# Two-pass token mixer beside the expert gathers of a hybrid GLA/RetNet + PEER decoder layer

## Chip, cores and metric

One NeuronCore of a Trainium2 chip runs the kernel. The metric is the device time of one execution in microseconds, as the median of several runs.

## What is computed

One decoder layer on 1,024 tokens of width 1,024 in float32, with 16 meta tokens ahead of them. All of it is one launch.

```python
h = concat([pad(48), meta(16), x(1024)])                     # 17 chunks of 64 rows
# token mixers: one input projection, two head groups, one output projection
proj = rmsnorm(h, g1) @ w_in            # gq gk gv gg ga | rq rk rv rg
o_gla = silu(gg) * head_rmsnorm(gla_chunked(q, k, v, log_sigmoid(ga @ w2 + b) / 16))
o_ret = silu(rg) * head_layernorm(retention_chunked(rope(rq), rope(rk), rv))
h = h + concat([o_gla, o_ret]) @ w_out
# PEER: for each token 8 heads x 16 experts out of 16,384
s = (rmsnorm(h, g2) @ w_q) . subkeys;  two top-16, 256 sums, top-16 of them -> idx, softmax g
h = h + sum_k g_k * gelu(u[idx_k] . xn) * v[idx_k]           # rows of 1024 from two tables
out = rmsnorm(h, gf)[:, 64:]
```

Both recurrences carry a state from chunk to chunk: S (gated linear attention, GLA) and R (retention). Nothing else ties the two groups together before the output projection. For PEER 128 slots per token are gathered; u and v lie side by side in one table, so a slot is a row of 8 KB for each of 128 tokens.

## The kernel before

The rows are cut into tiles of 128: tile 0 of the mixer holds the meta tokens (`meta=True`), tiles 1 to 8 the real ones. PEER counts its tiles from 0 to 7. Two blocks follow each other, and all engines meet between them.

**`mixer_phase`** keeps all of `w_in` (12.6 MB) in SBUF and runs `tile(t)` nine times: 0, 1 and 8 unrolled, 2 to 7 in a loop. A tile on TensorE is, in this order: gate rank (L233), projections of 512 columns each (L171, 8 matrix products), gate (L243), the cumulative sums (L256 to L259), transposes of q and k (L275, L279), transposes of the next tile's rows (L181), scores (L194, L198), state updates (L295, L299) and outputs (L212 to L220). ScalarE evicts PSUM and does Exp, Ln, Silu and Sqrt, each of which may need a table load. VectorE applies decays, rotary embedding and masks, updates the states (L513 to L526) and ends with `finish` (L423): mean, norm, gain and gate. SP stores a finished tile to `mixed_dram` (L141). At its end the block loads `w_out` and projects tile 1 (L326).

**`peer_phase`** first loads `w_q` and the subkeys, which TensorE transposes (L805), makes the queries (L771), scores (L783) and the first of four parts of the routing of tile 0 (`route`, L944: top-16 by MAX8, FIND_INDEX8, MATCH_REPLACE8; `publish` writes the indices, L1040). Then `tile(t)` runs for each of eight tiles. A tile has 128 slots, one after the other on every engine:

- GpSimd gathers row n into `rows[n % 8]` (L723) when TensorE has finished with the row eight slots earlier (`row_free`).
- VectorE multiplies the u half with the tile's rows and sums to one number per token (L1089), after `row_in`.
- ScalarE does Gelu (L898), times the softmax weight (L900), and scales a folded identity by it (L904): `diag[n % 4]`.
- TensorE adds diag x v half into two PSUM banks (L821) and signals `row_free`.

The next tile's work is written by hand between these slots, with the slot of each piece listed in `STEADY` and `FIRST`: transposes and output projection (`mix`, `out`), residual, norm, queries, scores and 57 search steps (one per slot from 52 on). In tile 0 the three other parts of its own routing stand in slots 3 to 51 as well. At a tile's start VectorE adds the sums of the tile before (L1061) before TensorE may begin the new one. All engines execute in order; a `wait_ge` holds back all that stands behind it on that engine.

```python
with pe.Fori(2, TILES) as t:      # mixer_phase
    tile(t)
tile(TILES, final=True)
...
tile(0, first=True)               # peer_phase
with pe.Fori(1, TILES - 1) as t:
    tile(t)
tile(TILES - 1, last=True)
```

Of the kernel before, what the change touches and what calls it, by code (L numbers as in the profile page):

```python
# [25 lines left out]
IN_WIDTH = 3088  # L38
W_PARTS = [(GA, RV), (GQK, GV), (GV, GG), (RV, RG), (GG, GA), (RG, IN_WIDTH)]

# [8 lines left out]
C_ID, C_ONE, C_EPS, C_IOTA, C_FOLD, C_END = 0, 128, 129, 130, 146, 210  # L49
M_TRI, M_REV, M_MASK, M_DMAT, M_XI, M_ZETA, M_GAM, M_IND, M_END = 0, 128, 256, 384, 896, 1152, 1156, 1158, 1160  # L50
ROPE_W = 96


def mixer_phase(nc, block, io, shared, sem):


    cst = shared["cst"]
    ident = cst[:, C_ID:C_ID + P]
    with ExitStack() as ctx:
        def sb(name, shape, dt=F32):  # L60
            return ctx.enter_context(nc.sbuf_tensor(name, shape, dt))

        def ps(name):
            return ctx.enter_context(nc.psum_tensor(name, [P, BANK], F32))

        h_all = shared["tiles"]
        w_in = sb("w_in_sb", [P, KC, IN_WIDTH])
        mix = sb("mix_sb", [P, M_END])
        rope = sb("rope_sb", [P, TILES + 1, ROPE_W])
        gain1 = sb("gain1", [P, D])  # L70
        xn = sb("xn", [P, D])
        xT = sb("xT", [P, KC, P])
        junk = sb("junk", [P, D], mybir.dt.bfloat16)
        stat = sb("stat", [P, 4])
        gaT = sb("gaT", [RANK + 1, P])
        w2b = sb("w2b", [RANK + 1, HEADS * DK])
        absz = sb("absz", [P, 256])
        log_a = sb("log_a", [P, 256])
        decay = sb("decay", [P, 3, 256])
        a_last = sb("a_last", [P, PAIRS, 2])  # L80
        gqk = sb("gqk", [P, 512])
        gqkk = sb("gqkk", [P, 3, 256])
        gT = sb("gT", [P, PAIRS, P])
        gqs = sb("gqs", [P, PAIRS, 2, P])
        ropeA = sb("ropeA", [P, 512])
        rqk = sb("rqk", [P, 512])
        kz = sb("kz", [P, 256])
        rT = sb("rT", [P, 2 * PAIRS, P])
        rqx = sb("rqx", [P, PAIRS, P])
        att_g = sb("att_g", [P, HEADS, P])  # L90
        att_r = sb("att_r", [P, HEADS, P])
        v_g = sb("v_g", [P, 512])
        v_r = sb("v_r", [P, 512])
        gate = sb("gate", [P, D])
        S_prev = sb("S_prev", [P, PAIRS, 256])
        S_mid = sb("S_mid", [P, PAIRS, 256])
        R_prev = sb("R_prev", [P, PAIRS, 256])
        sq = sb("sq", [P, 512])
        sq2 = sb("sq2", [P, D])
        hstat = sb("hstat", [P, 32])  # L100
        hg = sb("hg", [P, 3, DV])

        o_sb = sb("o_sb", [P, 2, PAIRS, 2, DV])
        o_g = o_sb[:, 0].rearrange("p a e d -> p (a e d)")
        o_r = o_sb[:, 1].rearrange("p a e d -> p (a e d)")

        pa = shared["banks"] + [ps(f"pa{i}") for i in range(2, 8)]
        pT = [pa[2], pa[3]]


        @block.sync
        def _(sp):

            sp.wait_ge(sem["pad_zeroed"], 1)
            sp.dma_start(h_all[P - NMETA:P, 0, :], io["meta_tokens"][:, :]).then_inc(sem["x0_in"], 16)
            sp.dma_start(cst[:], io["cst"][:, :]).then_inc(sem["cst_in"], 16)
            sp.dma_start(gain1[:], io["norm1_gain"][0:1, :].to_broadcast([P, D])).then_inc(sem["gain1_in"], 16)

            def columns(i):
# [14 lines left out]
            for i in range(3, len(W_PARTS)):  # L134
                columns(i)
# [429 lines left out]

class Ahead:  # L570

# [646 lines left out]
```

## Time and profile before

| | |
|---|---|
| median of 3 runs | 3254.75 us (3253.73 to 3266.41) |
| profiled execution | 3252.32 us |
| its span | 3250.5 us |
| mean granted TensorE clock | 0.817 |
| busy: TensorE, VectorE, ScalarE, GpSimd | 75%, 59%, 35%, 39% of the span |
| HBM read, written | 1115.60 MB, 8.39 MB |
| chain that ended last | DMA 49%, TensorE 13%, issue 9%, VectorE 6%, ScalarE 4%, GpSimd 2% |

The span is cut into 40 slices of 81 us on the profile's page. DMA moves 6 to 26 GB/s in slices 3 to 6 and 390 to 420 GB/s from slice 9 on. A window of the trace gives, for each engine, the busy time and the number of instructions in it, then the granted clock as a share of full speed, the DMA engines' busy share and the rate. A timeline row gives the start, the duration, the engine, the line, what is written and read, and in brackets how long the engine was idle before it and who released it. Matrix products in float32 are recorded twice.

### The profile page before, as it was taken

Reading aid. Unit: us, or ns where it says so; the run is one execution under the profiler, and the core shown is the slowest. Engines: PE = TensorE matmul, PEld = TensorE weight load, DVE = VectorE, ACT = ScalarE, POOL = GpSimd, SP = SyncE. Lnnn points to the kernel's source line nnn. Section 1 sums busy time; section 2 is a strip of 40 time slices with the busy share of each in tenths; the row PEclk is TensorE's granted clock in tenths of the full one; section 3 lists DMA queues with packets and bytes.
Section 4 is the critical chain, followed back from the end, with each engine's and each line's share of the span. In section 5 each row is a group of like instructions: output and inputs, shape, how many; then the busy total and the mean of one; then the engine's idle time right before and its main releaser. Section 6 shows DMA issues by size and latency. Waiting matters only on the chain.

```text
span 3250.5 us, 42584 instructions
## 1 busy us (share of the span) xinstructions
PE 2423.6 (75%) x12718; PEld 909.1 (28%) x12718; DVE 1922.8 (59%) x4599; ACT 1144.2 (35%) x3512; POOL 1279.8 (39%) x1095
## 2 busy tenths in 40 slices
PE   7999998778667766876577658765786678666666
PEld 4555554424113311331134112411241124111111
DVE  1233232687855885588557855785578556865444
ACT  2233231343344333333333334334333343333333
POOL 0000000454544444444444444454444444555553
PEclk9999998889679867896789678967896689667666
DMA  6000003899999999999999999999999999999997
GB/s 231 7 6 13 6 26 138 330 419 418 419 418 418 418 414 395 412 418 415 394 417 418 413 394 415 419 416 391 415 419 416 395 411 419 416 403 415 420 419 319
DMA packets 166417, 1127.01 MB, mean 347 GB/s; under 512 B 17345, under 2 KB 17490, under 8 KB 35090
## 3 DMA queue, kind: packets, MB, share of 16 engines
q0 software_dynamic: 147552, 1074.00, 80.6%
q1 hardware_dynamic: 18610, 50.05, 4.0%
q8 instruction: 105, 1.72, 0.2%
q14 instruction: 150, 1.23, 0.1%
HBM read 1115.60 MB, written 8.39 MB: 346 GB/s over the span
## 4 chain that ended last, share of the span: by engine, by line
DMA 49%; PE 13%; issue 9%; DVE 6%; ACT 4%; POOL 2%; POOLq 0%; DVEq 0%; ACTq 0%; SPq 0%
DMA rows<-in_peer_uv,idx_cur 49%; PE o_ps L821 9%; DVE rows L1089 3%; PE bank L750 2%; POOL rows L723 2%; PE bank L771 1%; ACT diag L904 1%; ACT coef L900 1%; ACT acts L898 1%; DVE h_ring L1061 1%; DVE topi L961 1%; DVE s_ps L966 0%; DVE pos L991 0%; DVE cand L996 0%; ACT L898 0%
## 5 line engine op out<-in xcount | busy, mean ns | idle before, releaser
L821 PE MATMUL o_ps<-rows,diag 64*64 64x512 f32 x8192 | 1485.3, 811 | 776.9 <-ACT diag L904 732.9
L723 POOL DMA_INDIRECT rows<-in_peer_uv,idx_cur x1024 | 1243.8, 1215 | 1326.4 <-PE o_ps L821 1076.6
L1089 DVE SCALAR_TENSOR_TENSOR rows<-rows,xn_cur 128x1024 f32<-128x1024 f32 x1024 | 1252.0, 1224 | 842.7 <-DMA rows<-in_peer_uv,idx_cur 841.2
L821 PEld LDWEIGHTS o_ps<-rows,diag 64*64 64x64 f32 x8192 | 291.6, 162 | 1848.9 <-issue 1835.6
L898 ACT ACTIVATE acts<-dots 128x1 f32<-128x1 f32 x1024 | 207.4, 203 | 1528.7 <-DVE rows L1089 1493.6
L904 ACT ACTIVATE diag<-cst_sb,coef 128x64 f32<-128x64 f32 x1024 | 356.0, 348 | 96.8 <-ACT coef L900 1.9
L171 PE MATMUL bank<-w_in_sb,xT 128*128 128x512 f32 (+1 forms) x832 | 363.7, 594 | 1.7 <-DMA w_in_sb<-in_w_in 1.7
L900 ACT ACTIVATE coef<-acts,g_cur 128x1 f32<-128x1 f32 x1024 | 301.5, 294 | 33.2
L716 POOL COPY idx_cur<-idx_next 128x16 uint32<-128x16 uint32 x64 | 34.0, 531 | 615.7 <-DVE idx_next L1040 588.1
L771 PEld LDWEIGHTS bank<-xT_b,w_q 128*128 128x128 f32 x2048 | 244.8, 197 | 96.0 <-issue 94.4
L771 PE MATMUL bank<-xT_b,w_q 128*128 128x128 f32 x2048 | 266.7, 286 | 0.8 <-ACT xT_b L859 0.8
L171 PEld LDWEIGHTS bank<-w_in_sb,xT 128*128 128x128 f32 x832 | 158.9, 194 | 184.5 <-issue 180.1
L750 PE MATMUL bank<-tiles,xT_b 128*128 128x512 f32 x224 | 118.3, 653 | 0.0
L1089 DVE DVE_READ_ACCUMULATOR rows<-rows,xn_cur 128x1 f32 x1024 | 84.4, 82 | 0.0
L961 DVE FIND_INDEX8 topi<-top,s_ps 128x8 uint32<-128x128 f32 x256 | 69.5, 290 | 0.0
L956 DVE MAX8 top<-s_ps 128x8 f32<-128x128 f32 x256 | 56.8, 284 | 16.2 <-PE s_ps L783 16.1
L750 PEld LDWEIGHTS bank<-tiles,xT_b 128*128 128x128 f32 x224 | 40.5, 201 | 80.5 <-issue 79.1
L1022 DVE TENSOR_TENSOR hot<-hot,topf 128x256 f32<-128x256 f32 x128 | 49.0, 424 | 6.7
L991 DVE FIND_INDEX8 pos<-best,cand 128x8 uint32<-128x256 f32 x128 | 52.0, 419 | 0.0
L493 DVE COPY gqs<-pa 128x128 f32<-128x128 f32 x16 | 3.9, 286 | 80.5 <-PE pa L275 80.5
L986 DVE MAX8 best<-cand 128x8 f32<-128x256 f32 x128 | 47.9, 416 | 0.2
L521 DVE SCALAR_TENSOR_TENSOR S_prev<-S_mid,a_last,pa 128x256 f32<-128x256 f32 x18 | 7.8, 477 | 63.3 <-PE pa L220 63.2
(159 smaller groups left out, 1214.5 us busy)
## 6 DMA issues: line engine op xcount, KB each, us to landing
rows<-in_peer_uv,idx_cur POOLq DMA_INDIRECT x1024, 15.1
w_in_sb<-in_w_in SPq DMA_DIRECT2D x5, 2048.0 KB, 17.0
w_q<-in_peer_w_q SPq DMA_DIRECT2D x4, 2048.0 KB, 16.7
mixed_dram<-tiles SPq DMA_DIRECT2D x8, 512.0 KB, 2.6
tiles<-in_w_out SPq DMA_DIRECT2D x4, 1024.0 KB, 8.0
h_ring<-in_x SPq DMA_DIRECT2D x8, 512.0 KB, 8.5
out_dram<-h_ring SPq DMA_DIRECT2D x8, 512.0 KB, 8.2
tiles<-in_x SPq DMA_DIRECT2D x1, 3584.0 KB, 24.5
```

The costliest lines, as they stand in the source:

```text
L171: last = nc.tensor.matmul(bank[:, skip:BANK], src[:, k, :], w[:, k, col + skip:col + BANK], start=(k == 0), stop=(k == KC - 1))
L723: pool.indirect_dma_start(out=rows[:, n % RR, :], out_offset=None, in_=io["peer_uv"], in_offset=bass.IndirectOffsetOnAxis(ap=idx_cur[:, n: ...
L750: last = nc.tensor.matmul(q_ps[half][:], xT[:, k, :], w_out[:, k, BANK * half:BANK * (half + 1)], start=(k == 0), stop=(k == KC - 1))
L771: last = nc.tensor.matmul(q_ps[g % 2][:, P * (n % 4):P * (n % 4 + 1)], w_q[:, k, P * n:P * (n + 1)], xT[:, k, :], start=(k == 0), stop=(k ...
L821: product = nc.tensor.matmul(o_ps[r][HALF * i:HALF * (i + 1), :], diag[toks, n % DR, :], rows[toks, n % RR, D + BANK * i:D + BANK * (i + 1 ...
L898: A(acts[:, one], dots[:, one], ACT.Gelu).then_inc(sem["gelu"], 1)
L900: A(coef[:, one], acts[:, one], ACT.Copy, scale=g_cur[:, one]).then_inc(sem["coef"], 1)
L904: A(diag[:, n % DR, :], fold, ACT.Copy, scale=coef[:, one]).then_inc(sem["diag"], 1)
L956: last = V.max(top[:, n, eight], sub[n])
L961: last = V.max_index(topi[:, n, eight], top[:, n, eight], sub[n])
L991: last = V.max_index(pos3[:, h, eight], best[:, h, eight], sums[h])
L1089: V.scalar_tensor_tensor(rows[:, n % RR, 0:D], rows[:, n % RR, 0:D], 1.0, xn_cur[:], ALU.mult, ALU.mult, accum_out=dots[:, n:n + 1]).then_ ...
```

## The change

The two blocks become one program (`program`), and the SBUF is laid out by hand (`layout`): what is used at different times shares addresses.

- **In front** stay mixer tiles 0 (meta), 1 and 2 (`EARLY = 2`), each as two generators, `gla(t)` of 16 steps and `ret(t)` of 13, drawn in the order of `HEAD_ORDER`. The output projection, queries and scores of PEER tile 0 come between mixer tiles 1 and 2; its whole routing, all four parts, stands on VectorE between the steps of mixer tile 2, three search steps to one mixer step. The early weights of retention lie in `rows`, so gathers 0 to 5 of tile 0 wait for `rg_ps` and later ones for the end of mixer tile 2 (`mixed_r`).
- **Tile 0 of PEER** carries the GLA steps of mixer tiles 3 to 8: 16 steps in slots 0 to 15 and 80 in slots 60 to 126. The transposed rows go to `rows_T_dram` for later.
- **Tile 1** carries the retention steps of the same tiles: 13 in slots 0 to 12, 65 in slots 60 to 121. The retention weights are loaded again, and the rows come back from `rows_T_dram`.
- For tiles 0 to 2 of PEER, `w_out`, `w_q` and the subkeys do not fit. They are **streamed** through three buffers of 0.5 MB (`load_chunk`), 26 chunks per tile; from tile 3 on they are resident, loaded at the end of tile 1 and the start of tile 2. Scores are copied to SBUF (`copy_scores`) so that the mixer may use their banks.
- Weights come from the host in the order of their use, subkeys already transposed; the gain of the first norm is applied when VectorE evicts the transposed rows (`copy_xT`).
- Tiles 2 to 6 run in a loop with `STEADY` as before, tile 7 last.

The core of the diff:

```diff
+EARLY = 2
+CHUNKS, CHUNK_BUFS = KC + HC + 2, 3
+GLA_STEPS, RET_STEPS = 16, 13
+HEAD_ORDER = "gggrrggggrrggg" "rrr" "ggrgrgrgrgrr"
...
-FIRST = Ahead(mix=19, out=range(23, 31), residual=(32, 36), root=37, norm=41, rows=42, query=range(46, 78, 2),
-              score=range(56, 88, 8), search=range(62, 120), per_slot=1, exp=116, publish=120)
+PAUSED = dict(mix=18, out=range(21, 29), residual=(30, 31), root=32, norm=35, rows=36, query=range(39, 55),
+              score=range(56, 60), search=range(60, 118), exp=115, publish=120, streamed=True)
+GLA_SLOTS = {**spread(GLA_STEPS, range(0, 16)), **spread(GLA_STEPS * 5, range(60, 127))}
+RET_SLOTS = {**spread(RET_STEPS, range(0, 13)), **spread(RET_STEPS * 5, range(60, 122))}
...
     @block.gpsimd
+        def gather(t, n, first=False):
+            if first and n < RR:
+                pool.wait_ge(sem["rg_ps"], EARLY)
+                if n >= 6:
+                    pool.wait_ge(sem["mixed_r"], EARLY)
...
     @block.tensor
+        def gla(t, resumed=0):
+            for k in range(KC):                                                        # step 1
+                last = mm(gates_ps[0:RANK, 0:P], m["wga"][:, k, :], xT[:, k, :], start=(k == 0), stop=(k == KC - 1))
+            last.then_inc(sem["ga_ps"], 1)
+            yield
...
+            pe.wait_ge(sem["gaT"], t + 1)                                              # step 4
+            mm(gates_ps[:, P:P + 256], gaT[:, :], w2b[:, :], start=True, stop=True).then_inc(sem["z_ps"], 1)
+            yield
...
+        def tile(t, at=None, mixing=None, first=False):
+            for n in range(SLOTS):
+                if at is not None:
+                    ahead(t + 1, n, at)
+                    if mixing is not None:
+                        for _ in range(at.mixing.get(n, 0)):
+                            next(mixing)
+                pe.wait_ge(sem["diag"], t * SLOTS + n + 1)
+                if n == 0 and not first:
+                    pe.wait_ge(sem["summed"], 2 * t)
...
+        tile(0, WITH_GLA, chain(gla(3), gla(4, resumed=2), *(gla(t) for t in range(5, TILES + 1))), first=True)
+        pe.wait_ge(sem["S_new"], TILES + 1)
+        tile(1, WITH_RET, chain(ret(3), ret(4, resumed=3), *(ret(t) for t in range(5, TILES + 1))))
...
+        with pe.Fori(EARLY, TILES - 1) as t:
+            tile(t, STEADY)
+        tile(TILES - 1)
...
     @block.scalar                                                                     # gla, steps 4 and 7
+            act.wait_ge(sem["z_ps"], t + 1)
+            A(log_a[:], gates_ps[:, P:P + 256], ACT.Abs).then_inc(sem["absz"], 1)
+            act.wait_ge(sem["absz"], 3 * t + 1)
+            A(log_a[:], log_a[:], ACT.Exp, scale=-1.0).then_inc(sem["absz"], 1)
+            act.wait_ge(sem["absz"], 3 * t + 2)
+            A(log_a[:], log_a[:], ACT.Ln, bias=cst[:, C_ONE:C_ONE + 1]).then_inc(sem["absz"], 1)
+            yield
...
+                A(diag[:, n % DR, :], fold, ACT.Copy, scale=coef[:, one]).then_inc(sem["diag"], 1)
...
+                    if mixing is not None:
+                        for _ in range(at.mixing.get(n, 0)):
+                            next(mixing)
...
     @block.vector                                                                     # gla, step 4
+            dve.wait_ge(sem["absz"], 3 * t + 3)
+            V.scalar_tensor_tensor(log_a[:], gates_ps[:, P:P + 256], 0.0, log_a[:], ALU.min, ALU.subtract).then_inc(sem["log_a"], 1)
+            yield
...
+                if n in at.search:
+                    next(routing, None)
...
+                if mixing is not None:
+                    for _ in range(at.mixing.get(n, 0)):
+                        next(mixing)
...
     @block.sync
+        def load_chunk(T, c):
+            if c >= CHUNK_BUFS:
+                name, count = chunk_read(T, c - CHUNK_BUFS)
+                sp.wait_ge(sem[name], count)
...
+            sp.dma_start(chunk(c), source).then_inc(sem["chunk_in"][c % CHUNK_BUFS], 16)
```

The steps of `gla` by number, TensorE / ScalarE / VectorE: 1 gate rank / evict, square of the next row / -; 2, 3 q and k projection in halves / root of the row, evict / reciprocal (3); 4 gate / Abs, Exp, Ln / log decay; 5, 6 v projection / scale the next row (5), evict (6) / -; 7 cumulative sums / four Exp / decays onto q and k; 8, 9 gate projection / Silu (9) / -; 10 transposes / evict / gqs; 11 row transposes / - / evict with gain; 12 scores / - / mask; 13 chunk states / - / S_mid; 14 outputs / evict / S_prev; 15 - / square / sum; 16 - / Sqrt / norm, gain and gate. Of `ret`: 1 to 6 three projections in halves, with rotary embedding (2), evict (4) and Silu (6); 7 transposes / evict / decay; 8 scores / - / mask; 9 chunk state; 10 outputs / evict / R_prev; 11 - / square / mean and centring; 12 - / Sqrt / sum; 13 - / - / norm, gain, bias and gate.

## Rows read from the trace of the kernel before

**Rows 1.** Windows of the span: busy time of each engine, PEclk, DMA share, GB/s.
```profile
120.00:540.00 420.00, 415.34 (x1497) 221.42 (x1496) 128.70 (x267) 125.63 (x210) 0.00 (x0) 0.99 0.05 21
...
1260.00:1592.00 332.00, 234.65 (x1360) 79.03 (x1360) 221.53 (x536) 122.49 (x405) 155.35 (x137) 0.80 1.01 410
...
1296.00:1318.00 22.00, 22.00 (x93) 6.56 (x96) 10.89 (x19) 7.40 (x27) 7.35 (x7) 0.98 1.01 419
...
1460.00:1500.00 40.00, 27.29 (x128) 4.92 (x128) 34.30 (x96) 13.02 (x46) 19.55 (x18) 0.66 1.01 417
```
**Rows 2.** Timeline of TensorE in the mixer: start, duration, engine, line, what, count.
```profile
117.39 1.92 PE L233 MATMUL pa<-xT,w_in_sb 128*16 128x128 f32 x16
...
469.65 1.92 PE L233 MATMUL pa<-xT,w_in_sb 128*16 128x128 f32 x16
471.50 7.13 PE L171 MATMUL bank<-w_in_sb,xT 128*128 128x512 f32 x16
...
479.19 14.00 PE L171 MATMUL bank<-w_in_sb,xT 128*128 128x512 f32 x32
493.03 0.59 PE L256 MATMUL pa<-log_a,mix_sb 128*128 128x256 f32 x2
...
519.96 0.46 PE L212 MATMUL pa<-v_g,att_g 128*128 128x128 f32 x2 [0.42 <-DVE S_mid L513]
...
524.16 0.49 PE L219 MATMUL pa<-v_r,att_r 128*128 128x128 f32 x2
```
**Rows 3.** Timeline of VectorE from the first search to the first dot.
```profile
573.79 0.89 DVE L956 MAX8 top<-s_ps 128x8 f32<-128x128 f32 x4 [16.11 <-PE s_ps L783]
...
590.85 0.19 DVE L1040 SCALAR_TENSOR_TENSOR idx_next<-cand 128x32 uint32<-128x32 f32 x1
...
602.01 1.23 DVE L1089 SCALAR_TENSOR_TENSOR rows<-rows,xn_cur 128x1024 f32<-128x1024 f32 x1
```
**Rows 4.** Timeline of SP's DMA issues.
```profile
128.06 352.85 SPq L141 DMA_DIRECT2D mixed_dram<-tiles  x7
...
926.64 0.35 SPq L671 DMA_DIRECT2D xn_next<-mixed_dram  x1
```
**Rows 5.** The page's DMA issues: count, KB each, median us to landing.
```profile
mixed_dram<-tiles SPq DMA_DIRECT2D x8, 512.0 KB, 2.6
...
xn_next<-mixed_dram SPq DMA_DIRECT2D x7, 512.0 KB, 9.1
```
**Rows 6.** Timeline of TensorE between the mixer and the first slot.
```profile
531.10 16.23 PE L326 MATMUL bank<-tiles,xT 128*128 128x512 f32 x32 [0.69 <-ACT xT L389]
...
560.49 10.17 PE L771 MATMUL bank<-xT_b,w_q 128*128 128x128 f32 x64 [0.78 <-ACT xT_b L859]
...
582.19 7.31 PE L771 MATMUL bank<-xT_b,w_q 128*128 128x128 f32 x64
```
**Rows 7.** Timeline of TensorE where the output projection stands between slots.
```profile
1293.07 3.78 PE L750 MATMUL bank<-tiles,xT_b 128*128 128x512 f32 x4
1296.78 1.09 PE L821 MATMUL o_ps<-rows,diag 64*64 64x512 f32 x8
...
1297.80 1.98 PE L750 MATMUL bank<-tiles,xT_b 128*128 128x512 f32 x4
```
**Rows 8.** Timeline of all engines in one slot of tile 2.
```profile
1325.97 1.23 DVE L1089 SCALAR_TENSOR_TENSOR rows<-rows,xn_cur 128x1024 f32<-128x1024 f32 x1 [1.25 <-DMA rows<-in_peer_uv,idx_cur]
...
1328.36 1.99 PE L821 MATMUL o_ps<-rows,diag 64*64 64x512 f32 x8 [1.40 <-ACT diag L904]
```
**Rows 9.** Timeline of all engines at the gate of a mixer tile.
```profile
420.59 0.38 ACT L355 ACTIVATE absz<-pa 128x256 f32<-128x256 f32 x1
420.99 1.28 ACT L357 ACT_TABLE_LOAD   x1
...
424.55 0.42 DVE L460 SCALAR_TENSOR_TENSOR log_a<-pa,absz 128x256 f32<-128x256 f32 x1 [2.90 <-ACT absz L359]
```
**Rows 10.** Timeline of TensorE at the start of tile 2.
```profile
1265.02 1.99 PE L821 MATMUL o_ps<-rows,diag 64*64 64x512 f32 x8 [6.68 <-DVE h_ring L1061]
```

More of the change, by code:

```diff
@@ L570, with __init__ @@
 class Ahead:
-    def __init__(self, mix, out, residual, root, norm, rows, query, score, search, per_slot, exp, publish):
+    def __init__(self, mix, out, residual, root, norm, rows, query, score, search, exp, publish, streamed=False, mixing=()):
         self.mix, self.root, self.norm, self.rows, self.exp, self.publish = mix, root, norm, rows, exp, publish
@@ L1008, in route @@
-                step.done(V.tensor_scalar(pos2[:, PW:2 * PW], pos[:, slots], 15, None, ALU.bitwise_and))
-                step.wait(dve)
-                step.done(V.tensor_copy(posf, pos2))
+                    for n in four:
+                        last = V.match_replace(sub[n % 4], top[:, n, eight], sub[n % 4], LOWEST)
+                step.done(last)
+                yield
+                step.wait(dve)
+            heads_ = range(HP * part, HP * (part + 1))
+            slots = slice(PW * part, PW * (part + 1))
@@ new lines, in route @@
+            yield
+            step.wait(dve)
+            sums = [cand[:, 256 * h:256 * (h + 1)] for h in range(PH)]
+            pos3 = pos[:].rearrange("p (h k) -> p h k", k=TOPK)
+            for half in range(2):
+                eight = slice(8 * half, 8 * half + 8)
+                for h in heads_:
+                    last = V.max(best[:, h, eight], sums[h])
+                step.done(last)
+                yield
+                step.wait(dve)
+                for h in heads_:
+                    last = V.max_index(pos3[:, h, eight], best[:, h, eight], sums[h])
+                step.done(last)
+                if half == 0:
+                    step.wait(dve)
+                    for h in heads_:
+                        last = V.match_replace(sums[h], best[:, h, eight], sums[h], LOWEST)
+                    step.done(last)
+                yield
+                step.wait(dve)
@@ new lines, in route @@
+            step.wait(dve)
+            step.done(V.tensor_copy(posf, pos2))
+            step.wait(dve)
+            yield
+            iota = cst[:, C_IOTA:C_IOTA + TOPK].unsqueeze(1).to_broadcast([P, PW, TOPK])
+            f4 = topf[:].rearrange("p (h c) k -> p h c k", c=SIDES)
+            hot3 = hot[:].rearrange("p (n a) -> p n a", a=TOPK)
+            for c in range(SIDES):
+                place = posf[:, PW * c:PW * (c + 1)].unsqueeze(2).to_broadcast([P, PW, TOPK])
+                step.done(V.tensor_tensor(hot3, place, iota, ALU.is_equal))
@@ new lines, in _ @@
+        for t in range(EARLY):
+            run(HEAD_ORDER, g=gla(t), r=ret(t))
+        dve.wait_ge(sem["gain2_in"], 16)
+        residual(0, 0)
+        residual(0, 1)
+        normed(0)
+        routing = chain.from_iterable(route(0, part, True) for part in range(PARTS))
+        mixing = dict(g=gla(EARLY), r=ret(EARLY))
+        for i, which in enumerate(HEAD_ORDER):
+            next(mixing[which])
+            for _ in range(HEAD_SEARCH):
+                next(routing, None)
+            if i == HEAD_PUBLISH:
+                assert next(routing, None) is None
+                for part in range(PARTS):
+                    publish(0, part, first=True)
```

2050 lines of the change are left out of this document (1128 added, 922 removed).

## The prediction, made before the changed kernel was run

> **What bounds the kernel now.** I read the windows by stage first [rows 1]. From 120 to 540 us TensorE is busy for 415 of 420 us and the DMA engines move 21 GB/s: this is the mixer, one tile every 58.7 us (L233, which opens a tile on TensorE, stands at 117.39 and six tiles later at 469.65) [rows 2]. From 592 us on it is the reverse: the DMA share is full at 410 GB/s and TensorE is busy for 235 of 332 us [rows 1]. That is the gather stage: 1,024 gathers of 128 rows of 8 KB (1.05 MB each), one DMA slot every 332/128 = 2.59 us, the tile boundary included. The two stages use different resources and stand one behind the other, since no gather can start before the mixer has ended and routing has given indices: the first indices come at 590.85 and the first dot of tile 0 runs at 602.01 [rows 3]. The time is therefore 602 us of head, eight gather tiles, and a short tail (span 3250.5, execution 3252.3, median of the runs 3254.75).
>
> **The change, part by part.**
>
> **The head gets shorter.** Three tiles stay in front instead of nine. Tile 1 of the old order ends on TensorE at 117.4 [rows 2]; the new order has the same instructions up to there, so I keep 118. Behind it: VectorE's normalisation, 10 us (SP issues the store of the finished tile at 128.06 [rows 4]) and, new, that store and a load before the output projection, 2.6 us and some 4 with an idle queue [rows 5]: 136. Transposes and copies: 5. Projection: 16.2. Residual, root, norm, transposes: about 8. All 16 queries together: 10.2 + 3 x 7.3 = 32 [rows 6]. Scores and a copy: 3. Routing begins near 200. One part of routing takes 591.04 - 573.79 = 17.25 us of VectorE [rows 3]; now all four are done before the first gather, 69 us, with about 11 us of the third mixer tile's VectorE steps between them: first index near 281. The rest of that mixer tile (outputs, two roots, the scaling) holds back the first dot and all gathers from the seventh on, which reuse its SBUF: 18 us more. First dot near 299: the head gives **303 us** (I allow 288 to 315).
>
> **Six mixer tiles move beside the gathers.** From the rows of one mixer tile [rows 2] the gated-linear half takes on TensorE: 1.9 (L233) + three projections of 6.92 + 0.6 + 1.2 + 0.4 + 1.0 + 0.9 + 1.1 + 4.2 = 32.2 us, and retention the rest of 58.3 us, 26.1. (1.9 is 469.65 to 471.50; a projection is half of 479.19 to 493.03; 4.2 is 519.96 to 524.16; the small ones are the other groups between these.) A gather slot costs TensorE 1.0 us when it follows other work at full clock (L821 at 1296.78, next group at 1297.80) [rows 7]. So with 16 steps, one per slot, a gated-linear tile takes 32.2 + 16 x 0.95 = 47.4 us, in which the DMA would have needed 16 x 2.5 = 40: already TensorE's work alone is above the gathers' rate. Retention: 26.1 + 13 x 0.95 = 38.5 against 32.5.
>
> **The steps' order adds a stall.** All three engines work in order. TensorE does step k, then waits for the diagonal of its slot; ScalarE does Gelu, coefficient and diagonal of a slot and then its part of step k; VectorE does the dot, a search step (17.25/14 = 1.23 us) and then its part of step k, and in steps 3, 4, 7, 10, 15 and 16 it waits there for ScalarE's part of the same step, in 11 to 14 for TensorE's. From there to the next slot on TensorE lie a dot and ScalarE's three instructions: 1325.97 to 1328.36, 2.4 us [rows 8]. I walked one tile through by these durations: a step ends when TensorE's own work is done or when that chain is, whichever is later. Take step 4 as example: Abs to Ln with two table loads is 3.9 us and the subtraction follows at 424.55 [rows 9]; with 0.4 for it and 2.4 + 0.95 behind, TensorE finishes the next slot 7 us after this one, though its own work there is 4.4 (half a projection and a slot): 2.5 lost. In the same way the other steps lose 2.2 (1), 1.2 (8), 1.7 (10), 1.4 (11), 2.1 (12), 1.5 (13), 0.3 (14), 2.4 (15), 2.7 (16), together 18 us, so 65.5 per gated-linear tile. Retention loses 0.7, 1.8, 2.1, 1.5, 2.5, 3.3 and 2.8 (steps 3, 7, 8, 9, 11, 12, 13): 14.6, so 53 per tile. Where steps share a slot (80 steps in 67 slots, 65 in 62) each such pair saves about 2 us.
>
> **Tile 0** then takes: first mixer tile 61 (no search in it), slots 16 to 59 128, five tiles 5 x 65.5 - 26 = 301: **490** instead of 325 (602.0 to 926.6, where SP issues the load that each start releases [rows 3, 4]). Slots 16 to 59: eight rows are ready when they start, so 36 gathers x 2.5 = 90, and 23 streamed chunks of 0.52 MB at 419 GB/s [rows 1] = 29, and some waiting at the ends; TensorE would need some 100. **Tile 1**: 50, 135, 5 x 53 - 9 = 256, 8 for six slots without steps, and 8 for the boundary (at one of them L821 stands idle for 6.7 us, until VectorE has added the old sums [rows 10], and about 1 is lost around it), which nothing hides now: **457** instead of 334. **Tile 2** carries the loads of the resident weights, 13.6 MB, a third of it under the end of tile 1: + 20. The stores and loads of x, rows_T and half tiles go by while the DMA engines have idle time: nothing, and 10 us if not.
>
> **TensorE's clock** is the last term. In dense stretches it is at its upper level (2.4 GHz; granted 0.98), in stretches of one slot per 2.5 us the mean is 0.66, mostly the lower one (1.2 GHz) [rows 1]. A slot then takes 1.99 us instead of 1.09, and the first pair of a projection 3.78 instead of 1.98 [rows 7, 8]. Steps 15, 16 and 1, and 10 to 13 of a gated-linear tile and 11 to 13 of a retention tile are such thin stretches. Lower bound: none falls, 0. Upper: each costs 3 to 7 us, 12 tiles, 75. I take one recovery and one slow slot per half tile, 1.8 + 0.9 = 2.7, x 12 = 32.
>
> Here a page of the Trainium skill speaks against this change: TensorE: Matmul & The Clock Gate, section HAM oscillation, says that groups of matmuls shorter than the waits between them start slow each time, and that this cost is paid once per group. The rows agree for single slots; by that rule the upper bound above would stand in the place of my 32.
>
> A second rule: ScalarE: Activation LUTs, section What ACT_TABLE_LOAD costs, counts 1,283 ns for a load and a drain of 1,380 ns beside it; by the Trainium skill the chain of step 4 would be 2.8 us longer. The load is the same here (1.28), but nothing stands behind it (Abs 0.4, load 1.3, Exp 0.4, load 1.3, Ln 0.5 fill the 3.9 us from 420.59 on) [rows 9], so I count no drain.
>
> **Sum:** 3250.5 - 303 + 165 + 123 + 20 + 32 = 3287.5 of span; + 1.8 around it and + 2.4 from this execution to the median gives **3292 us**, 1.1% slower.
>
> **The rivals.**
> *The engines overlap and no stall forms* (the other side). If ScalarE and VectorE run a slot ahead, only sums count. Tile 0: 6 x 32.2 + 83 x 0.95 + 128 = 400. Tile 1: 6 x 26.1 + 75 x 0.95 + 135 + 16 = 379. Sum: 3250.5 - 303 + 75 + 45 + 20 + 4 = **3092**. For it: in the mixer alone TensorE is busy 99% with the same dependences [rows 1]. Against: there nothing of the next tile hangs on the last step of the other engines; here each slot does. Chance 0.12. *Half of the stall*: the steps are spread with more room than my walk shows, or gathered rows let VectorE run ahead: tile 0 and 1 each 45 to 60 us shorter, **3190**. Chance 0.2. The two tiles together cost 288 us more than before in my sum; from under 251 on the kernel is faster, from under 235 by over 0.5%, all else as there.
> *The clock stays low in the mixing stretches*: + 43 to 60 over mine, **3340**. For it: the slow single slots [rows 8]; against: TensorE is busy for about 70% there, between the two levels seen. Chance 0.13.
> *The streamed chunks set the pace.* Three buffers; a 0.5 MB load beside gathers lands after 9.1 us, against 2.6 without them [rows 5]. If three loads share that time the pace is 3.8 us per slot, as in my 128; if the queue serves them one by one it is over 8 and two times 23 chunks cost 4 us more each: **3475**. Against: such a landing time is mostly waiting in a full queue, and three loads wait together. Chance 0.05.
> *The change does not do what it says* (gathers do not start early, since the gather of row 6 waits for the mixer): the head's gain would shrink by 20 to 40. Inside the range.
>
> **How the numbers follow.** The forecast 0.5 (own range 3240 to 3335), no stall 0.12, half stall 0.2, clock 0.13, chunks 0.05. The range 3140 to 3370 leaves out nearly the whole first rival and the chunks. 0.5% (16 us) is about what a measurement of this kernel can tell from no change. Faster by more (under 3238): 0.12 + 0.2 + 0.03 of the forecast = 0.35. Same: 0.15. Slower: 0.50.
>
> **What would show it.** First dot of tile 0 at 285 to 315: else the head is wrong. The start of tile 1 (its copy of xn_cur) near 790 and of tile 2 near 1250. In the mixing stretches slots every 3.8 to 4.3 us, DMA share near 0.6, TensorE about 70% busy, and its waits for the diagonal behind steps 4, 7, 10 to 16; if it is over 90% busy there the second rival holds. Granted clock there under 0.8 is the clock rival. From tile 2 on 332 us per tile. A head that is long because its own steps wait, or chunks landing after more than 12 us, would make it wrong upwards; ScalarE or VectorE a slot ahead, downwards.

## The result, and the profile after

The changed kernel takes **3295.4 us** (median; 3291.2 to 3302.4) against 3255.7 us before (median of four runs each): ratio 1.0117, 95% interval 1.0087 to 1.0147. It is 1.2% slower, where 3292 us had been forecast. The profiled execution took 3291.87 us with a span of 3290.1.

The same windows as in [rows 1], now by the stages of the new order (columns as there): the head from 120 us; slots 0 to 15, 16 to 59 and 60 to 127 of tile 0; slots 0 to 12, 13 to 59 and 60 to 121 of tile 1; tile 2; tile 3.

```profile
120.00:296.00 176.00, 127.88 (x566) 84.11 (x566) 82.46 (x309) 28.42 (x49) 5.98 (x7) 0.81 0.34 117
296.00:364.00 68.00, 53.44 (x246) 21.04 (x246) 27.16 (x54) 37.07 (x80) 18.02 (x19) 0.88 0.85 325
364.00:495.00 131.00, 101.76 (x684) 51.69 (x688) 56.62 (x94) 46.51 (x148) 49.74 (x47) 0.96 0.99 407
495.00:803.00 308.00, 257.57 (x1206) 110.84 (x1201) 178.20 (x499) 168.31 (x358) 72.88 (x73) 0.91 0.73 264
803.00:877.00 74.00, 46.79 (x188) 16.95 (x192) 28.87 (x54) 23.45 (x56) 13.66 (x14) 0.78 0.85 321
877.00:1017.00 140.00, 110.85 (x712) 55.75 (x704) 59.87 (x98) 48.73 (x157) 50.80 (x50) 0.90 1.01 415
1017.00:1293.00 276.00, 221.50 (x908) 81.61 (x912) 178.34 (x493) 98.01 (x249) 69.07 (x68) 0.89 0.74 269
1298.00:1660.00 362.00, 233.31 (x1380) 78.96 (x1372) 221.80 (x534) 123.36 (x406) 159.96 (x141) 0.78 1.00 416
1660.00:1985.00 325.00, 227.61 (x1360) 77.76 (x1360) 220.54 (x533) 123.29 (x405) 154.01 (x136) 0.83 1.01 420
```

No stage repeats the two of before. Where mixing runs between slots (495 to 803, 1017 to 1293), TensorE is busy for 84% and 80% and the DMA share is 0.73: neither is full. Where weights are streamed (364 to 495, 877 to 1017) and from 1298 on, the DMA engines are full.

The starts of the tiles, by VectorE's first dot of each (timeline of VectorE, to compare with [rows 3]):

```profile
296.35 1.22 DVE L1364 SCALAR_TENSOR_TENSOR rows<-rows,xn_cur 128x1024 f32<-128x1024 f32 x1
...
802.91 1.22 DVE L1364 SCALAR_TENSOR_TENSOR rows<-rows,xn_cur 128x1024 f32<-128x1024 f32 x1
...
1298.29 1.22 DVE L1364 SCALAR_TENSOR_TENSOR rows<-rows,xn_cur 128x1024 f32<-128x1024 f32 x1 [0.16 <-DVE xn_cur L1359]
```

| part of the span, us | before | after | difference | in the forecast |
|---|---|---|---|---|
| head, to the first dot | 602.0 | 296.4 | -305.7 | -303 |
| tile 0 | 325.0 | 506.6 | +181.6 | +165, clock +16 |
| tile 1 | 333.5 | 495.4 | +161.9 | +123, clock +16 |
| tile 2 | 331.9 | 361.5 | +29.6 | +20 |
| tiles 3 to 7 and the tail | 1658.1 | 1630.3 | -27.8 | 0 |

The last line was not foreseen: these tiles hold nothing that the change touches, and each is 5 to 7 us shorter than before.

**The stall.** What TensorE and VectorE waited for in the slots 60 to 127 of tile 0 (waits of each engine: total us, times, longest), and TensorE in those of tile 1:

```profile
PE bank L764 <- ACT diag L1002: 41.3, 31, 3.1
...
DVE log_a L1071 <- ACT log_a L843: 43.6, 5, 10.9
DVE decay L1078 <- ACT decay L859: 27.4, 5, 7.4
DVE gqs L1088 <- ACT gT L870: 18.7, 5, 4.2
...
PE bank L764 <- ACT diag L1002: 52.3, 33, 4.9
```

One such wait, step 3 to 4 of a gated-linear tile (timelines of ScalarE, VectorE and TensorE):

```profile
574.96 0.36 ACT L839 ACTIVATE log_a<-bank 128x256 f32<-128x256 f32 x1
575.34 1.28 ACT L841 ACT_TABLE_LOAD   x1
576.63 0.42 ACT L841 ACTIVATE log_a<-log_a 128x256 f32<-128x256 f32 x1
577.07 1.28 ACT L843 ACT_TABLE_LOAD   x1
578.36 0.51 ACT L843 ACTIVATE log_a<-log_a,cst 128x256 f32<-128x256 f32 x1
578.89 1.28 ACT L996 ACT_TABLE_LOAD   x1
580.50 0.20 ACT L996 ACTIVATE acts<-dots 128x1 f32<-128x1 f32 x1 [0.33 <-DVE rows L1364]
...
578.90 0.42 DVE L1071 SCALAR_TENSOR_TENSOR log_a<-bank,log_a 128x256 f32<-128x256 f32 x1 [9.29 <-ACT log_a L843]
579.25 1.22 DVE L1364 SCALAR_TENSOR_TENSOR rows<-rows,xn_cur 128x1024 f32<-128x1024 f32 x1
...
581.62 1.09 PE L764 MATMUL bank<-rows,diag 64*64 64x512 f32 x8
```

VectorE stands for 9.3 us in its mixer step; the next dot (579.25) can only follow the subtraction, and Gelu, coefficient and diagonal (to 581.5) follow the dot. This is the chain of the walk. Here it takes 2.7 us from the start of the subtraction to the product.

**The late weights.** At the start of tile 1, SP's issues and TensorE's wait (timelines of SP and of TensorE):

```profile
800.96 0.34 SPq L281 DMA_DIRECT2D mixed_dram<-o_g  x1
801.35 0.43 SPq L266 DMA_DIRECT2D wrqk_p<-in_wrqk  x1
...
805.55 0.33 SPq L295 DMA_DIRECT2D xT_p<-rows_T_dram  x1
...
823.93 5.97 PE L458 MATMUL bank<-wrqk_p,xT_p 128*128 128x512 f32 x8 [18.72 <-DMA xT_p<-rows_T_dram]
```

The late retention weights are issued only after SP has waited for the last gated-linear output (the store at 800.96), though the space of the last of them was free 20 us before (the run with moved loads, below, issues it at 780.9). All of them and the transposed rows then share full DMA engines with the gathers.

### The profile page after: what moved, and what is told of

Read it like the earlier page. It is cut to its first block, busy times and chain, and to the rows that moved or that the text cites. A ratio compares the mean times of both kernels' runs of the same rounds, so it can differ in the third digit from the quotient of the medians.

```text
span 3290.1 us, 42134 instructions
## 1 busy us (share of the span) xinstructions
PE 2394.4 (73%) x12702; PEld 906.5 (28%) x12702; DVE 1916.4 (58%) x4600; ACT 1221.2 (37%) x3583; POOL 1229.8 (37%) x1092
## 4 chain that ended last, share of the span: by engine, by line
DMA 43%; PE 27%; DVE 11%; issue 8%; ACT 7%; POOL 2%; SPq 2%; POOLq 0%; DVEq 0%; ACTq 0%
DMA rows<-in_peer_uv,idx_cur 36%; PE bank L764 10%; PE bank L458 9%; DVE rows L1364 4%; PE bank L683 3%; DMA stream<-in_peer_w_q 3%; POOL rows L438 2%; PE bank L706 2%; ACT diag L1002 2%; DMA stream<-in_w_out 1%; ACT coef L998 1%; DMA xn_next<-mixed_dram 1%; ACT acts L996 1%; ACT L996 1%; SPq L403 1%
## 5 line engine op out<-in xcount | busy, mean ns | idle before, releaser
L764 PE MATMUL bank<-rows,diag 64*64 64x512 f32 x8192 | 1412.5, 774 | 722.2 <-ACT diag L1002 690.1
L764 PEld LDWEIGHTS bank<-rows,diag 64*64 64x64 f32 x8192 | 280.1, 156 | 1675.8 <-issue 1659.8
L1002 ACT ACTIVATE diag<-cst,coef 128x64 f32<-128x64 f32 x1024 | 358.3, 350 | 95.4 <-ACT coef L998 1.1
L706 PEld LDWEIGHTS bank<-xT_b,w_q 128*128 128x128 f32 x1280 | 151.8, 195 | 67.1 <-issue 59.8
L706 PE MATMUL bank<-xT_b,w_q 128*128 128x128 f32 x1280 | 167.1, 285 | 0.0
L706 PE MATMUL bank<-xT_b,stream 128*128 128x128 f32 x768 | 100.1, 287 | 22.1 <-DMA stream<-in_peer_w_q 21.3
L706 PEld LDWEIGHTS bank<-xT_b,stream 128*128 128x128 f32 x768 | 92.7, 198 | 52.8 <-DMA stream<-in_peer_w_q 39.2
L683 PE MATMUL bank<-w_out,xT_b 128*128 128x512 f32 x160 | 85.7, 661 | 0.0
L458 PE MATMUL bank<-wgv,xT 128*128 128x512 f32 x144 | 68.9, 626 | 2.6 <-DMA wgv<-in_wgv 2.6
L458 PE MATMUL bank<-wrqk_p,xT_p 128*128 128x512 f32 x96 | 55.1, 727 | 21.0 <-DMA xT_p<-rows_T_dram 18.7
L458 PE MATMUL bank<-wgqk,xT 128*128 128x512 f32 (+1 forms) x144 | 64.4, 595 | 0.0
```

Of the source, the lines that this page charges most:

```text
L458: last = mm(ps[:, skip:BANK], src[:, k, :], w[:, k, skip:BANK], start=(k == 0), stop=(k == KC - 1))
L683: last = mm(q_ps[half][:], xT_b[:, k, :], w[:, BANK * half:BANK * (half + 1)], start=(k == 0), stop=(k == KC - 1))
L706: last = mm(q_ps[g % 2][:, P * (n % 4):P * (n % 4 + 1)], w[:, k, :], xT_b[:, k, :], start=(k == 0), stop=(k == KC - 1))
L764: product = mm(o_ps[r][HALF * i:HALF * (i + 1), :], diag[toks, n % DR, :], rows[toks, n % RR, D + BANK * i:D + BANK * (i + 1)], start=(n = ...
L1002: A(diag[:, n % DR, :], fold, ACT.Copy, scale=coef[:, one]).then_inc(sem["diag"], 1)
```

## The experiments

In all of them the times of slots are read from VectorE's dots.

**Where the 28 us came from.** The change allots SBUF anew. The buffer `rows`, which all gathers write, began at byte 123872 of a partition before, 224 bytes past a multiple of 256; after, it stands behind the constants at byte 5120, a multiple of 256. Two kernels, each with one number altered, the width of the constants (every buffer laid out behind them moves by the same amount; `rows` is the one that the gathers, nine tenths of all bytes, write to):

```
e1 (before):  C_FOLD, C_END = 0, 128, 129, 130, 146, 210   ->  ... 146, 218
e2 (after):   C_GAIN1, C_END = ..., 146, 210, 218           ->  ... 210, 280
```

> The kernel before, with eight more columns of constants, so that the buffer of gathered rows begins at a multiple of 256 bytes in SBUF, as it does in the kernel after the change (before, it begins 224 bytes past one). Nothing else is altered. Theory 'place of the rows': the 28 us that the tiles from tile 3 on gained through no part of the mixer's change are this; then tiles of 332 us become about 326.5, the tiles that only move data (six or more of the eight) save 5.5 us each, and the time is 3207 to 3225 us. Rival 'it comes from the new order': 3255 us, within 5.

Measured: **3204.2 us** (3203.1 to 3205.5), ratio 0.9856 to the kernel before, interval 0.984 to 0.9873.

> The kernel after the change, with the rows moved back to 224 bytes past a multiple of 256. Theory 'place of the rows': tiles from tile 3 on go from 326.5 to about 332 us, so 3325 to 3340 us. Rival 'it comes from the new order': 3295 us, within 5.

Measured: **3324.1 us** (3320.9 to 3330.0), ratio 1.023, interval 1.0213 to 1.0247. Both sides hold, though each time lies just below the range given for it, by 3 and by 1 us. The page's row of the gathers (count, median us to landing) and its line of DMA packets, then the window of tile 3 (columns as in [rows 1]), first of the kernel before, then of e1:

```profile
rows<-in_peer_uv,idx_cur POOLq DMA_INDIRECT x1024, 15.1
...
DMA packets 166417, 1127.01 MB, mean 347 GB/s; under 512 B 17345, under 2 KB 17490, under 8 KB 35090
...
1592.40:1924.00 331.60, 235.70 (x1360) 78.01 (x1360) 220.99 (x536) 122.50 (x405) 155.95 (x136) 0.79 1.00 411
```
```profile
rows<-in_peer_uv,idx_cur POOLq DMA_INDIRECT x1024, 14.8
...
DMA packets 166417, 1127.01 MB, mean 352 GB/s; under 512 B 17345, under 2 KB 17490, under 8 KB 35090
...
1573.20:1899.50 326.30, 231.28 (x1360) 78.26 (x1360) 221.20 (x535) 122.50 (x405) 152.71 (x136) 0.81 1.00 415
```

The same packets and bytes, and DMA engines as full, in less time. Tiles of 332 us become 325.4 to 326.3 in e1, and in e2 those of 326 become 331. In e1 all eight tiles gain, 48 us together; in e2 tiles 0 and 1, where the DMA share is 0.73 in the long stretches, stay as they were (505.3 and 494.6 us), so only 29 us are lost. The Trainium skill, DMA: Bandwidth & Descriptors, section How a descriptor splits into AXI transactions, says that a transaction must start at a multiple of 256 bytes, so that a descriptor that does not start there also fetches bytes that nobody uses, and can need one transaction more. It says so of what a transaction reads; here the end that moved is the one written to. The sign agrees; the size here is 1.9% (332 to 325.7 us). What was measured is that the place decides, not which step inside the DMA engines costs the time; and since both good places are multiples of 512 bytes too, these runs do not tell which multiple counts.

So the change itself, rows at equal places, costs 3295 - 3204 = **91 us** (2.8%), or 3324 - 3252 = 72 at the other place; 29 to 48 us of it were hidden by an accident of addresses.

**The late weights.** The loads moved ahead of the last `store_gla`, each behind a wait for the projection that last read its space:

```
 for t in range(EARLY + 1, TILES + 1):
     ...
+    if t == TILES:
+        sp.wait_ge(sem["gqk_ps"], TILES + 1); load_weights("wrqk", late, "w_late")
+        sp.wait_ge(sem["gv_ps"], TILES + 1);  load_weights("wrv", late, "w_late")
+        sp.wait_ge(sem["gg_ps"], TILES);      load_weights("wrg", late, "w_late")
     store_gla(t)
```

> The kernel after, but SyncE starts the late retention weights as soon as the projections of the last gated-linear tile have been read, ahead of the store of that tile and not behind it. Theory 'queue': the gap of 29 us between two slots at 808 us was the wait for this transfer, so it shrinks to 5 to 12 us, tile 1 takes 475 us and not 495, and the time is 3270 to 3280 us. Rival: the constants and transposed rows, still behind the store, land as late as before, the gap stays and the time is 3295 us.

Measured: **3278.9 us** (3276.6 to 3280.0), 16 less than after; tile 1 takes 481.0 us for 495.4. The wait of 18.7 us for the transposed rows is replaced by one of 7.7, and slots 0 to 12 take 62.0 us for 73.9. The first theory holds, though tile 1 stays 6 us above its 475.

**The order of steps.** ScalarE's and VectorE's steps one and two slots later than TensorE's; what is left at the end goes into the last slot:

```
+def lagged(mixing, n, lag):
+    if n == SLOTS - 1:
+        return sum(c for m, c in mixing.items() if m > n - 1 - lag)
+    return mixing.get(n - lag, 0)
-    for _ in range(at.mixing.get(n, 0)):        (ScalarE and VectorE)
+    for _ in range(lagged(at.mixing, n, 1)):    (2 on VectorE)
```

> The kernel after, with ScalarE's steps of the mixers one slot and VectorE's two slots behind TensorE's. Theory 'in-order waits': the slots 60 to 127 of tile 0 are long because an engine that stands in a mixer step waits for the engine before it in the same slot (VectorE for ScalarE 43.6 + 27.4 + 18.7 us there); with the work apart by a slot, these waits go and the stretch falls from 308 to 275 to 290 us, that of tile 1 from 275 to 255 to 265, and the time to 3240 to 3265 us. Rival 'TensorE's own work': it is busy 258 us of the 308, and the chain of a tile only gets longer, so 3290 to 3310 us.

Measured: **3227.0 us** (3225.5 to 3228.6), 68 us less than after and 0.7% below the kernel before (0.991 to 0.9943). It is less than either theory said: the waits cost more than the 30 to 55 us that the first one gave them. Slots 60 to 127 of tile 0 take 277.0 for 308.0 us, those of tile 1 247.1 for 280.9, slots 0 to 15 of tile 0 52.5 for 68.1; some 18 us of this are lost again in the streamed slots of both tiles and in tile 2, where the DMA engines are full. TensorE's waits in tile 0's stretch:

```profile
PE bank L582 <- DVE S_mid L1114: 15.6, 4, 5.0
PE bank L485 <- ACT stream L972: 1.8, 1, 1.8
PE bank L771 <- ACT diag L1009: 0.3, 1, 0.3
```

The 41.3 us of waiting for the diagonal are 0.3; a new wait, for the intermediate state, has come in their place. The same with VectorE's steps alone, one slot later:

> The kernel after, with VectorE's steps of the mixers alone one slot later and ScalarE's in the slot where they were. It tells which of the two in-order waits the 68 us of the run with both were. Theory 'VectorE ahead of the next product': VectorE's waits for ScalarE held back the next product and with it ScalarE's next diagonal, for which TensorE waited 41 + 52 us; one slot for VectorE brings half or more, 3240 to 3262 us. Rival 'ScalarE ahead of its own diagonal': ScalarE stands in a mixer step, waiting for TensorE's matmuls of the same slot, before it makes that slot's diagonal; then VectorE's slot alone brings under 15 us, 3280 to 3295 us.

Measured: **3260.5 us** (3253.0 to 3264.7). VectorE's slot alone brings 35 of the 68 us, so each engine's place matters; TensorE's wait for the diagonal in that stretch is 22.3 us. The first theory holds.

> The kernel after, with the exponentials, logarithms, roots and sigmoid-weighted gates of the mixers' steps from the fourth mixer tile on computed as plain copies of the same sizes: this part of the computation is left out, and with it some 54 table loads of 1283 ns in the slots 60 to 127 of tile 0 and some 20 in those of tile 1. Theory 'chain through ScalarE': 3 to 8 of these loads stand in the slots in which TensorE has least to do, ahead of the diagonal; the five gated-linear tiles fall from 308 to 275 to 290 us and the five of retention from 281 to 270 to 278, so 3255 to 3275 us. Rival 'TensorE and its clock': TensorE stays busy 258 of the 308 us and no stretch falls by more than 5 us, 3290 us.

Measured: **3254.9 us** (one execution; 3249.8 the kernel before beside it). ScalarE is busy for 98 us in the 291 of tile 0's stretch, where it was 168 in 308. The time lies at the edge of the first theory's range, and well outside the rival's: 17 and 14 us less in the two stretches and 6 in slots 0 to 15. TensorE's wait for the diagonal in tile 0's stretch is 30.7 us, where it was 41.3. So the table loads (with the functions behind them, which this kernel leaves out too) are a part of the chain, worth 37 to 40 us, and most of the wait is there without them; putting the steps into later slots, with all loads kept, brings 68.

**The clock.** Where TensorE has little to do, its clock falls. In the kernel with the lag (timeline of TensorE; then windows of the same place):

```profile
694.21 1.14 PE L568 MATMUL bank<-v_g,decay 64*128 64x256 f32 x8
700.37 0.76 PE L582 MATMUL bank<-v_g,att_g 128*128 128x128 f32 x2 [5.02 <-DVE S_mid L1114]
...
707.83 4.54 PE L771 MATMUL bank<-rows,diag 64*64 64x512 f32 x20
```
```profile
683.00:698.00 15.00, 12.35 (x84) 5.27 (x76) 9.44 (x26) 6.70 (x16) 5.03 (x5) 1.00 0.71 231
...
708.00:712.00 4.00, 4.00 (x20) 1.12 (x24) 3.90 (x9) 3.44 (x9) 0.94 (x1) 0.50 0.00 0
...
715.00:719.00 4.00, 4.00 (x17) 1.65 (x16) 3.97 (x7) 3.83 (x8) 1.38 (x2) 1.00 1.03 346
```

After 5 us of waiting the granted clock is 0.50, the lower of the two levels (1.2 GHz), and it stays there for some 12 us although TensorE is busy all the time again; from 715 us on it is 1.00. Against it, matmuls that nothing reads, in that place of each gated-linear tile:

```
+if t > EARLY:
+    for k in range(16):
+        mm(bank[4][:, 256:512], ident, v_g[:, 0:256], start=(k == 0), stop=(k == 15))
 pe.wait_ge(sem["S_mid"], t + 1)
```

> The kernel with the steps of ScalarE and VectorE one and two slots behind (3227 us), and 16 matmuls of 256 columns more in each gated-linear tile of tile 0's slots, placed where TensorE waits 5 us for the intermediate state; nothing reads them. In each of the five tiles the clock falls behind this place. Theory 'clock': kept busy there, TensorE keeps 2.4 GHz, the 8 to 12 us that follow cost half, and the stretch of slots 60 to 127 falls from 277 to 250 to 262 us at a granted clock of 0.95 or more, 3200 to 3212 us. Rival 'the thin place does not cause it': the clock stays at 0.91 and the stretch at 277 or some us more, 3227 to 3245 us.

Measured: **3238.1 us** (one execution); slots 60 to 127 of tile 0 take 285 us. Windows of that stretch, without the filler (486 to 763) and with it:

```profile
486.00:763.00 277.00, 255.82 (x1215) 115.20 (x1214) 176.72 (x498) 165.89 (x358) 74.52 (x74) 0.91 0.79 288
```
```profile
492.00:777.00 285.00, 273.03 (x1374) 136.97 (x1366) 176.95 (x499) 165.04 (x356) 76.59 (x74) 0.99 0.76 280
...
704.25 8.86 PE L579 MATMUL bank<-v_g,cst 128*128 128x256 f32 x32 [2.42 <-DVE att_g L1111]
```

The time is in the rival's range, the clock as the first theory had it: 0.99. So the thin place does cause the low clock, but the filler costs more than that gives back. It takes 7.2 to 8.9 us per tile, 39.2 in all five, and TensorE still waits up to 2.4 us in front of it for the masked scores. Without the filler TensorE is busy 273 - 39 = 234 us for 256: the low clock costs **22 us** in this stretch.

**What is left.** Five kernels more, on top of the lag. In the first, the late weights are moved as above, and for tile 2 SP's queue is set in another order:

```
+sp.wait_ge(sem["cur"], EARLY + 1)
+load_mixed(EARLY + 1)
 for g in range(3):
+    if g == 2:
+        store(EARLY - 1)
+        sp.wait_ge(sem["stored"], 16 * EARLY)
+        load_residual(EARLY + 1)
     sp.dma_start(w_q[:, 5 * g:5 * g + 5], ...)
```

> The kernel with the steps one and two slots behind (3227 us), the late weights ahead of the last gated-linear store (alone 16 us), and in tile 2 the next tile's mixed rows and residual issued ahead of the query weights. Theory 'each wait by itself': the weights' 16 us come in full, and the order in tile 2, in which TensorE waits 36 us for the mixed rows, brings 0 to 5 us, since the DMA engines are full in that tile whatever the order: 3206 to 3212 us. Rival 'the 36 us are a wait of its own': tile 2 falls from 361 to below 345 us, 3195 us or less.

Measured: **3205.0 us** (3202.9 to 3210.5), 22 below the lag alone. Tile 1 takes 451.0 us for 466.2, tile 2 358.8 for 367.1. TensorE's wait for the mixed rows at the start of tile 2, 36.4 us in the kernel after, is 1.6 us, and yet only 8 us come of it, somewhat more than the 0 to 5 expected: the DMA share of that tile is 1.00 to 1.01 with either order. There was little room: at its start the engines ran at 389 GB/s in the kernel with the lag (share 0.95 over 83 us) and now run at 424 (1.02 over 63 us), which alone is about 7 us. A wait that stands under full DMA engines is not worth its length. The next two move TensorE's output step by one slot and by two:

```
+if t > EARLY:
+    yield                      (c6: twice)
 if not meta:
     pe.wait_ge(sem["att_g"], t)
```

> The kernel of the run before this (steps one and two slots behind, both reorderings), with TensorE's output step of the gated-linear mixer one slot later, so that VectorE has the intermediate state ready for it. Theory 'the wait of 5 us is a matter of one slot, and the clock falls behind it': the slots 60 to 127 of tile 0 fall from 277 by 15 to 35 us, 3175 to 3195 us. Rival 'the wait moves to the next step': the stretch stays within 5 us, 3206 to 3212 us.

Measured: **3197.2 us** (3194.9 to 3201.1), between the two forecasts. The profiled executions are only 2.7 us apart (spans 3199.2 and 3201.9), the stretch takes 274.7 for 276.1 us, and the wait is still 4 us: in the stretch itself it went as the rival said. Of the 8 us between the medians the profiles show only those 3.

> As the kernel with TensorE's output step one slot later (3197 us), but two slots later. There the wait for the intermediate state was still 4 us: TensorE's slots are 2.1 us long around it and VectorE's 3.3, so that one slot gives 1 us. Theory 'VectorE sets the pace of these slots': one slot more gives another us for each tile and the clock falls still: 3190 to 3198 us. Rival 'two slots close the gap': no wait, a clock of 0.97 or more, 3170 to 3185 us.

Measured: **3198.5 us** (3195.0 to 3199.3), no different from one slot, with a stretch of 272.2 us and a clock of 0.93. It is the first theory, by half a microsecond outside its range, and not the rival: a wait of 2.6 us is left, and it too is followed by the lower clock.

The last two are fillers again, shorter ones:

> The kernel with lag and both reorderings (3205 us), and eight matmuls of 256 columns more in each gated-linear tile where TensorE waits for the intermediate state; 16 of them took 8.9 us there, so eight take 4.4 us, about what the wait lasts. Nothing reads them. Theory 'clock': they keep most of what 16 kept (granted clock 0.99 for 0.91) at no time of their own, and the slots 60 to 127 of tile 0 fall from 276 to 258 to 268 us: 3188 to 3198 us. Rival 'half a fill doesn't hold the clock': 0.92 and 276 us as before, 3203 to 3208 us.

Measured: **3195.6 us** (3189.9 to 3199.1), ratio to the kernel before 0.9831, interval 0.9814 to 0.9847, with a stretch of 267.8 us for 276.1:

```profile
488.00:756.00 268.00, 256.10 (x1295) 121.96 (x1294) 176.94 (x498) 165.67 (x358) 77.34 (x74) 0.99 0.84 320
```

The filler of eight (22.0 us in the five tiles) and the waits in front of it (6.1) take 28 us where the waits for the state took 15.6; TensorE's other work falls from 255 to 234 us, so the clock gives back 21. Eight matmuls pay where sixteen did not.

> The kernel with steps one and two slots behind, both reorderings and the output step two slots later (3198 us), with five matmuls of 256 columns more (2.7 us, the length of the wait left there) in each gated-linear tile of tile 0's slots, and the first tile's steps spread over slots 0 to 18 and 0 to 17 in place of 0 to 15 and 0 to 12. Theory 'both add up': the filler brings 5 to 10 us through the clock and the wider spread 3 to 6 us in each of the two tiles, since slots 13 to 20 are set by the DMA engines at 2.43 us with room on TensorE: 3175 to 3190 us, below the 3204 us of the kernel before with its rows at a multiple of 256. Rival 'the chunks that follow take it back': 3193 to 3200 us.

Measured: **3195.8 us** (3186.0 to 3203.4), ratio 0.981, interval 0.978 to 0.984. By the time alone this cannot be told from the kernel without filler and spread (3198.5). In the profile the filler brings 7 us (stretch 265.0 for 272.2), the wider spread nothing: slots 0 to 59 of tile 0 take 189.6 us for 186.5 with the narrow one, those of tile 1 203.4 for 203.3. What the first slots gain, the chunk slots lose: the rival.

## Why the prediction was right, and where it was not

The total was met to 3 us, and the mechanism forecast, in-order engines that stall each other between the slots, is there. But the closeness is luck: the stall was sized too large, the cost of a slot and of the low clock too small, one wait was missed and one effect not seen, and these cancel.

- **Head** (-303): -305.7. The first dot came at 296.35 for 299. Right in sum; the first indices came at 269.7, 11 us earlier than forecast, and the mixer tile behind them held back the dot for 27 us and not 18.
- **The streamed slots** (128 for 16 to 59 of tile 0, 135 for 13 to 59 of tile 1): 130.4 and 140.6. Near, and by the reason given: DMA share 0.99 to 1.01, chunks landing in 9.0 and 9.8 us, no one-by-one service.
- **The stall** (18 us per gated-linear tile, 14.6 per retention tile): the mechanism is shown by the lag (68 us). Its size was too large. For five tiles of tile 0 the forecast meant 5 x 32.2 + 68 x 0.95 = 226 us of TensorE's work in 301, so 75 idle; measured are 308 - 258 = 50. For tile 1: 5 x 26.1 + 62 x 0.95 = 189 in 256, so 67 idle; measured 276 - 221.5 = 54.5. Why it is smaller was not measured apart; an engine that has run ahead in a step without a wait would give back part of a later one, which the walk left out. The signs named beforehand differ accordingly: DMA share 0.73 for 0.6, TensorE 84% and 80% busy for 70%.
- **TensorE's clock** (2.7 us per half tile, 13.5 in each of these stretches): the term most too small. TensorE is busy for 258 us in tile 0's stretch, where the sum of the forecast gives 226 at full clock. With either filler, at a granted clock of 0.99, its work without the filler is 234 us. So 24 us are the clock, and 22 and 21 in the lagged kernels; in tile 1, where it is 221.5 for 189, no run parts the two. The step "one recovery and one slow slot per half tile" is what was wrong: after a thin place the clock stays low over some 12 us of dense work, as from 700.4 us on above. The rule of the Trainium skill that was weighed there (TensorE: Matmul & The Clock Gate, HAM oscillation, a cost for each group) points the right way: the upper bound that it would have put in, 31 us for five half tiles (an estimate from the 75 for twelve), is nearer to the 24 than my 13.5.
- **The gather slot on TensorE** (0.95 us): it is the rest of the difference between 258 and 226 us. In the kernel with eight filler matmuls the products with the diagonals take 72.8 us for 69 slots, 1.06 each, and everything else but the filler 161 us, as the forecast had it (5 x 32.2): 7 us in 68 slots.
- **ScalarE's table loads**: no drain shows between slots either. The load at 575.34 takes 1.28 us and the Exp behind it begins at 576.63, 0.01 us after its end. The choice of 1.28 was right.
- **Tile 1** was missed by 23 us in all (161.9 for 123 and 16 of clock), and its slots 0 to 12 alone by more, 73.9 us for 50: SP's queue. The prediction asks of each moved load what stands ahead of it, but took the late weights as ready; they stood behind a store that waits for the last gated-linear output, and TensorE stood for 18.7 us. Moving them gave 16 us; slots 0 to 12 then still took 62.0, with a wait of 7.7 us left in them.
- **Tile 2** (+20): +29.6. The loads of resident weights fill the DMA engines, as said, but it is 10 us more; what these are was not taken apart.
- **"From tile 2 on 332 us per tile"** is wrong: 325 to 327. Not by anything in the mixer; the place of `rows` in SBUF gives 28 us here. Without it the kernel is at 3324, 2.3% slower than the one before beside it.

Of the rivals, "no stall" is excluded by 50 + 54 us of idle time, and "half stall" and "clock stays low" each hold in part: less stall, more clock, though the mean granted clock was 0.91 and 0.89, not under the 0.8 that was to mark that rival. That the streamed chunks set the pace one by one did not happen.

**Where the head's gain went.** With the lag, both orders of the queue and the filler of eight (3195.6, span 3193.4), against the kernel before with its rows aligned (3204.2, span 3201.2), the parts are: head -303.5, tile 0 +139, tile 1 +121, tile 2 +32, the rest +3. One reason stands on the page, HBM traffic of before and after:

```profile
HBM read 1115.60 MB, written 8.39 MB: 346 GB/s over the span
```
```profile
HBM read 1165.94 MB, written 11.53 MB: 358 GB/s over the span
```

50 MB more are read, mostly weights streamed once for each of three tiles: an estimate of 118 us at the 426 GB/s of full DMA engines, if all of it came while they are full. In the stretches where they are full, the streamed slots of tiles 0 and 1 and tile 2, the kernel is 26, 33 and 32 us longer than the aligned one, 91 together. The other 202 us come where the mixers' steps stand between the slots, and there TensorE is the nearest limit: the mixers' matmuls are the same, and beside five gated-linear tiles it is busy for 256 of 268 us, 22 of them the filler. Beside the retention tiles it is busy for 217 of 245 us, so something is left there; it was not pursued. This kernel is 0.3% below the aligned one of before (ratios 0.9831 and 0.9856 to the same kernel, their intervals overlap), so the two can't be told apart: the overlap is there, and is paid for with traffic and TensorE's time in the slots.

## What to carry to other kernels

Before a change of order is costed, compare the addresses of the buffers that bulk DMAs write to: 224 bytes off a multiple of 256 cost this kernel 48 us, more than the change did net. When work of three in-order engines is put between the slots of a loop, give each engine its part a slot after its producer's; and a wait on TensorE is priced with the low clock that follows it. A wait found under full DMA engines is worth only what their bytes leave.

## What the runs showed of the hardware that was not expected

- Rows of 8 KB gathered to an address 224 bytes past a multiple of 256 in SBUF: 332 us per tile of 128 gathers, against 325.7 at a multiple of 256 (and of 512); shown in both directions.
- After a wait of TensorE of 5.0 us the granted clock went from 1.00 to 0.50 and stayed there over some 12 us of dense work; from 715 us on it was 1.00 again. After a wait of 2.6 us (output step two slots later) it was 0.50 too.
- Matmuls whose result nobody reads can make a stretch shorter: 40 of them (eight in each of five tiles) took it from 276.1 to 267.8 us, at a granted clock of 0.99 for 0.92. 80 of them made it longer, 285 us for 277, at 0.99 too.
